# A score's correction matmul on 64 partitions instead of 128, and its operand's buffer halved

## The edit

`klow` loses its dimension for the head of the pair: k_low of head 0 lies on partitions 0 to 63 and that of head 1 on 64 to 127 of one [128, 768] buffer, with no zeros. The second matmul of a score reads the head's own 64 partitions of `klow` and of `qsplit`, where it read 128 of both. The two memsets of the zeros at the start are gone. The buffer `kT`, which lay over `qh`, now lies over `klow`, so the subtraction that makes k_low is done in place. Waits and signals are the same.

```diff
-             ("sig", [P, 2, T], F32), ("qT", [P, T], F32), ("klow", [P, 2, T], F32R), ("rv", [P, T], F32),
+             ("sig", [P, 2, T], F32), ("qT", [P, T], F32), ("klow", [P, T], F32R), ("rv", [P, T], F32),
...
-            ("d1", [P, 10 * T], F32), ("kT", [P, T], F32))
+            ("d1", [P, 18 * T + 4 * NS + 2 * NP], F32), ("kT", [P, T], F32))
...
             dve.memset(hstat[:, 0, 0:1], 1.0).then_inc(seeded, 1)
-            for a in range(2):
-                dve.memset(klow[64 - 64 * a:128 - 64 * a, a, :].bitcast(F32), 0.0)
             dve.wait_ge(vec_ld, 32)
...
                 for a in range(2):
                     own, other = slice(64 * a, 64 * a + 64), slice(64 - 64 * a, 128 - 64 * a)
                     dve.tensor_tensor(qsplit[other, a, :], qT[own, :], qsplit[own, a, :].bitcast(F32), ALU.subtract)
-                    ins = dve.tensor_tensor(klow[own, a, :], kT[own, :], kdup[own, a, :].bitcast(F32), ALU.subtract)
+                    ins = dve.tensor_tensor(klow[own, :], kT[own, :], kdup[own, a, :].bitcast(F32), ALU.subtract)
                 ins.then_inc(kq_lo, 1)
...
+                own = slice(64 * a, 64 * a + 64)
                 pe.matmul(ps[:, 4 + i % 2, 0:w], kdup[:, a, m * P:(m + 1) * P], qsplit[:, a, c0:c0 + w],
                           start=True, stop=False)
-                pe.matmul(ps[:, 4 + i % 2, 0:w], klow[:, a, m * P:(m + 1) * P], qsplit[:, a, c0:c0 + w],
+                pe.matmul(ps[:, 4 + i % 2, 0:w], klow[own, m * P:(m + 1) * P], qsplit[own, a, c0:c0 + w],
                           start=False, stop=True).then_inc(rs, 1)
```

## The computation

```python
def retention_dir(q, k, v, log_gamma, inclusive):
    C = RET_CHUNK
    qc, kc, vc = to_chunks(q, C), to_chunks(k, C), to_chunks(v, C)
    ...
    scores = jnp.einsum('bhnid,bhnjd->bhnij', qc, kc) * dmat[None, :, None]
    o_intra = jnp.einsum('bhnij,bhnje->bhnie', scores, vc)
    ...
```

## Where the time went without the edit

| | before |
|---|---|
| median of 3 runs | 1311.3 us (1310.66 to 1311.31) |
| the profiled execution, its own time | 1311.31 us |
| its span | 1309.5 us |
| granted TensorE clock, mean | 0.996 |
| TensorE busy, matmuls | 1284.4 us, 98% of the span, 7352 matmuls |
| TensorE busy, weight loads | 1121.1 us, 86% |
| VectorE busy | 591.3 us, 45% |
| ScalarE busy | 411.1 us, 31% |
| the chain that ended last, by engine | TensorE 97%, VectorE 1% |

### One profiled run, no edit

How to read it: one execution, slowest core, us unless ns; L and a number is a source line. 1 busy time by engine, 2 the same in 40 slices (tenths; PEclk the granted TensorE clock), 3 DMA queues, 4 the chain that set the end, 5 groups by cost and what they waited for, 6 DMA issues and landing times.

```text
span 1309.5 us, 18155 instructions
## 1 busy us (share of the span) xinstructions
PE 1284.4 (98%) x7352; PEld 1121.1 (86%) x7352; DVE 591.3 (45%) x745; ACT 411.1 (31%) x485; POOL 0.2 (0%) x4
## 2 busy tenths in 40 slices
PE   6999999999999999999999999999999999999997
PEld 5999999999999988888887888888877788888776
DVE  7594584585586453223323643444412134333223
ACT  5362353253344242222222443333311022222212
POOL 0000000000000000000000000000000000000000
PEclk8999999999999999999999999999999999999999
DMA  4311211111111021211151122111221112111212
GB/s 165 131 49 33 77 33 49 63 46 48 60 48 49 33 65 49 79 55 59 64 193 49 33 81 65 64 60 57 72 76 56 49 49 64 64 64 64 81 33 97
DMA packets 23161, 85.86 MB, mean 66 GB/s; under 512 B 2512, under 2 KB 2768, under 8 KB 23120
## 3 DMA queue, kind: packets, MB, share of 16 engines
q1 hardware_dynamic: 22544, 83.90, 19.2%
q10 hardware_dynamic: 576, 1.38, 0.3%
HBM read 82.12 MB, written 3.15 MB: 65 GB/s over the span
## 4 chain that ended last, share of the span: by engine, by line
PE 97%; DVE 1%; issue 0%; DMA 0%; ACT 0%; DVEq 0%; SPq 0%; ACTq 0%
PE ps L958 86%; PE ps L1054 3%; PE ps L994 3%; PE ps L1047 1%; PE ps L1064 1%; PE ps L982 1%; PE ps L984 1%; PE ps L940 1%; PE ps L1030 0%; PE ps L1039 0%; PE ps L1035 0%; DVE h L847 0%; DMA x_in<-in_x_s 0%; DVE y L541 0%; DVE xn L535 0%
## 5 line engine op out<-in xcount | busy, mean ns | idle before, releaser
L958 PE MATMUL ps<-hn,split 128*128 128x256 f32 (+1 forms) x4656 | 830.0, 337 | 1.4 <-DVE h L847 1.1
L958 PEld LDWEIGHTS ps<-hn,split 128*128 128x128 f32 x4656 | 712.6, 190 | 90.6 <-issue 2.2
L520 DVE TENSOR_TENSOR split<-raw,split 128x1024 fp32r<-128x1024 f32 x134 | 163.7, 1224 | 235.9 <-ACT split L247 225.1
L247 ACT ACTIVATE split<-raw 128x1024 fp32r<-128x1024 f32 x134 | 140.7, 1053 | 165.8 <-PEq L1246 134.6
L958 PE MATMUL ps<-split,g 128*128 128x512 f32 x792 | 189.1, 397 | 3.1 <-issue 2.6
L958 PEld LDWEIGHTS ps<-split,g 128*128 128x128 f32 x792 | 147.0, 187 | 44.6 <-issue 10.1
L887 DVE SCALAR_TENSOR_TENSOR cb<-ps,vecs,cb 128x511 f32<-128x511 f32 x88 | 50.2, 612 | 114.6 <-ACT cb L493 110.8
L296 ACT ACTIVATE sig<-ps 128x768 f32<-128x768 f32 x36 | 29.2, 811 | 180.0 <-PE ps L958 180.0
L958 PE MATMUL ps<-split,merged 128*128 128x512 f32 x288 | 69.3, 397 | 0.8 <-issue 0.7
L958 PE MATMUL ps<-gated,split 128*128 128x512 f32 (+1 forms) x384 | 68.8, 338 | 0.0
L958 PEld LDWEIGHTS ps<-gated,split 128*128 128x128 f32 x384 | 59.5, 188 | 8.6
(11 more groups left out here) (106 smaller groups left out, 686.9 us busy)
## 6 DMA issues: line engine op xcount, KB each, us to landing
raw<-in_units SPq DMA_DIRECT2D x134, 512.0 KB, 3.3
strips<-in_strips SPq DMA_DIRECT2D x4, 896.0 KB, 4.7
x_in<-in_x_s SPq DMA_DIRECT2D x4, 512.0 KB, 5.2
h<-in_x_s SPq DMA_DIRECT2D x1, 2048.0 KB, 7.8
y_s<-h SPq DMA_DIRECT2D x4, 512.0 KB, 2.6
x_in<-in_x_p SPq DMA_DIRECT2D x2, 512.0 KB, 7.6
h<-in_x_p SPq DMA_DIRECT2D x1, 1024.0 KB, 10.3
y_p<-h SPq DMA_DIRECT2D x2, 512.0 KB, 2.8
```

Source lines behind the costliest of these rows:

```text
L247: act.activation(split[:, slot, 0, :], raw[:, slot % 2, :], ACT.Copy).then_inc(hi_split, 1)
L520: dve.tensor_tensor(split[:, slot, 1, :], raw[:, slot % 2, :], split[:, slot, 0, :].bitcast(F32), ALU.subtract).then_inc(lo_split, 1)
L958: ins = pe.matmul(out, w if stationary_w else x, x if stationary_w else w, start=start and i == 0, stop=stop and i == 2)
```

## On the chip

Slower: a run takes 1.4% more time than it did.

The changed kernel takes 1330.3 us (median of 4 runs, 1329.56 to 1330.47) against 1311.3 us before: a ratio of 1.0144, 95% interval 1.013 to 1.0158, so 19.0 us slower.

What follows compares the result with a forecast made beforehand. The prediction took TensorE, busy for 98% of the span, to bound the kernel where the change acts. It summed 1311.3 - 0 (memsets) + 8 (overlap lost at one edge) = 1319 us, with a range of 1309.5 to 1334 us.

Steps and rivals of the forecast that it cites:

- TensorE bounds this stretch, and what a score's second matmul loses goes to the end: Where the scores run among dense matmuls: TensorE, busy 98% of the span, passes any gain or loss to the end.
- The two memsets are worth nothing: At the start: removing two memsets of 698 ns, before the first input tile lands at about 6 us, gives 0 us.
- The shared buffer moves no wait: At the 8 subtractions into klow: they keep their 64x768 form and 954 ns, guarded by the same signals.
- Half the rows give no time back: At the 48 second matmuls: they still stream 512 or 256 columns, so half the rows alone give back nothing.
- the starts stay 0.22 to 0.23 us ahead of the next matmul's: At the 48 second matmuls: the distance from their start to the next matmul's remains 0.22 to 0.23 us.
- The overlap breaks where the rows change: Between half-row and full-row matmuls: the overlap with the neighbouring matmul is lost, an estimate no row of the trace shows.
- The strongest rival: At the second matmuls: half-row ones pipeline like full ones, load hidden, time stays 1311 us; chance of "same" 0.38.
- It breaks at one edge of each matmul, 0.17 us, 8 us in all: Likeliest case, at the 48 second matmuls: overlap lost at one edge, 396 - 230 = 0.17 us each, 8 us.
- Two edges by 0.17 us: Case at the 48 second matmuls: overlap lost on the way in and on the way out, 16 us.
- With the weight load of 0.19 us exposed at both edges, 34 us: Case at the 48 second matmuls: overlap lost and the 0.19 us weight load no longer hidden, at both edges, 34 us.

## Looking back

### Why the loss was forecast and its size missed

The main cause: the 48 matmuls on 64 rows stand alone among matmuls on 128 rows, so TensorE changes its form (128*128 to 64*128 or back) 96 times, and each change costs 0.20 us of a queue that is never idle there (busy for 358.0 of 358 us). 96 x 0.20 = 19 us is the measured loss, from 1311.3 to 1330.3 us. The full 128 rows put back, with all else as changed, gave 1311.4 us; half the changes of form, with as many half-row matmuls, gave 1320.8 us, against 1311.1 us for the same order with full rows.

- **TensorE bounds this stretch, and what a score's second matmul loses goes to the end: right.** TensorE is 98% busy before and after, and its busy time grew by 19.0 us (1284.4 to 1303.4) as the total did.
- **The two memsets are worth nothing: right.** With the 128 rows put back and the memsets still left out, the kernel took 1.0001 times what the original took (0.9991 to 1.001). The memsets ran at 1.1 to 2.7 us, while the first input had not landed.
- **The shared buffer moves no wait: right.** That same kernel has the halved buffer too, and in the changed kernel VectorE's subtraction into it lasts 953 ns, where it lasted 954.
- **Half the rows give no time back: right.** With each half-row matmul issued twice in a row, the kernel took 1339.5 us, 9.2 us more than the changed one. The second of the two lasts 0.39 us and adds 0.23 us to the queue with 512 columns, as a full one does (0.22). The forecast that the starts stay 0.22 to 0.23 us ahead of the next matmul's held neither for 256 columns, where it was 0.12 us before, nor beside a change of form, where it became 0.43 us.
- **The overlap breaks where the rows change: right, and given as an estimate then.** The strongest rival, that the half-row matmul overlaps like a full one and the time stays at 1311 us, did not come true. The Trainium skill, TensorEngine Tiling (Array Packing), Key Properties, says that changing the tiling mode, and not just the tile, drains TensorE. The trace agrees in that each change costs 0.20 us and two half-row matmuls in a row, on the same rows, overlap as full ones do; that the array is emptied to the last is not shown, as the records on both sides of a change still overlap by 0.07 us.
- **It breaks at one edge of each matmul, 0.17 us, 8 us in all: wrong.** This is the step that failed, and so the forecast of 1319 us was 11 us too low. The trace shows both edges: before the change of the kernel the weight loads of the half-row matmul and of the dense one behind it started 0.24 and 0.22 us ahead of their matmuls, and now each starts only with its own matmul. In the kernel with the half-row matmul doubled, the way in cost 0.20 us and the way out 0.21 us. Two edges by 0.17 us would have been 16 us, which the prediction had among its cases; nothing in the profile of before favoured one edge, as a matmul that stands alone between others of another form is entered and left. The rest, 16 to 19 us, is the size of an edge. It had been taken as the whole time by which two matmuls overlap, 396 - 230 ns. By the records only about 0.10 us of that overlap is lost (0.16 to 0.17 us became 0.07), and another 0.10 us, which had no term of its own, is a longer first matmul behind the change (0.50 for 0.39 us; 1.65 for 1.55 us for the dense six).
- **With the weight load of 0.19 us exposed at both edges, 34 us: did not happen.** An edge costs 0.20 us, less than a lost overlap with a whole load on top, 0.36 us. This case would have come to 1345 us, so the range, which ended at 1334 us, left out one of the prediction's own cases.

How the 0.20 us divides between the emptying of the array and the weight load is not settled. The ends of matmuls in the records are modelled, so the two halves of 0.10 us are readings of records and not of the array, and no run varied the load's size.

### What to carry to other kernels

Do not cut a lone matmul to 64 rows in a stream of 128-row matmuls to save zeros: the 64 rows of zeros cost no time here (0.39 us a matmul either way), and each change of form, in either direction, cost about 0.2 us, with TensorE as the limit. Count the edges, not the matmuls; if half-row matmuls are wanted, for space or for another reason, put them next to each other, as in the kernel that issued the second matmuls of two scores in a row, which halved the loss (1320.8 us for 1330.3) and added no wait of TensorE. When an estimate rests on an overlap that breaks, ask for both sides of the instruction before pricing one.

### What the runs showed of the hardware

- A passage between matmuls on 128 and on 64 rows costs 0.20 us at a granted clock of 1.00, on the way in (0.20) as on the way out (0.21), nearly the same for 512 and 256 columns (0.43 and 0.31 us from a half-row matmul's start to the next, for 0.22 and 0.12 us of full-row matmuls).
- The loss does not show as idle time of TensorE but as busy time: 98% before and after. Its signs in the profile are the longer record of the first matmul behind a change (0.50 us for 0.39) and idle time of the weight-load path put down to "issue", so to nothing that the profile shows (8.2 us before the 32 loads for klow).
- A matmul on 64 rows and one on 128 last the same, 0.39 us with 512 columns, when one like it stands ahead.
